# Sliding-window masks of a fused decoder block: a 0/1 product on VectorE in place of an added mask on TensorE

## The diff under test

The mask product of the sliding branch is gone from TensorE. VectorE multiplies the diagonal block of the exponentials by 0 or 1, in its place in the order of scores, and TensorE waits for that product ahead of the tile's diagonal block alone, which is now weighed last of the tile. The semaphore `sel_mul` is called `kept` and counts the products of both branches; the two constant masks become 0/1. The list of units stays as it is. Left out of the diff are three further lines with the new name of the semaphore.

```diff
--- before.py
+++ after.py
@@ -998,8 +998,7 @@
                 if d["br"] == 0:
                     key, mask = self.kcmpT[:, g, :], (0, 512, self.cbf[:, CB_CM + d["tc"] * 512:CB_CM + (d["tc"] + 1) * 512])
                 elif d["br"] == 1:
-                    neg = CB_WS if m < 4 else CB_CS
-                    key, mask = self.KnW[:, g, (i - 4) * 128:(i - 3) * 128], (128 * (m % 4), 128 * (m % 4) + 128, self.cbf[:, neg:neg + 128])
+                    key, mask = self.KnW[:, g, (i - 4) * 128:(i - 3) * 128], None
                 else:
                     key, mask = self.KnS[:, g, i * 128:(i + 1) * 128], None
                 ins = nc.tensor.matmul(bank[b][:, c0:c1], lhsT=key, rhs=self.qnT[:, d["h"], d["tc"] * 512 + c0:d["tc"] * 512 + c1], start=True, stop=True, skip_group_check=True)
@@ -1019,12 +1018,17 @@
                 if first:
                     clear(hd["clr"])
                 if d["br"] == 2:
-                    PE.wait_ge(S("sel_mul"), z)
+                    PE.wait_ge(S("kept"), z)
                 else:
                     PE.wait_ge(S("exp"), z)
                 val = self.vcaug[:, d["g"], :] if d["br"] == 0 else self.VaugW[:, d["i"] - 4, d["g"], :] if d["br"] == 1 else self.VaugS[:, d["i"], d["g"], :]
-                for j in range(d["c0"] // 128, d["c1"] // 128):
+                blocks = list(range(d["c0"] // 128, d["c1"] // 128))
+                if d["br"] == 1:
+                    blocks.append(blocks.pop(blocks.index(d["m"] % 4)))
+                for j in blocks:
                     o0 = (j % 2) * nv
+                    if d["br"] == 1 and j == blocks[-1]:
+                        PE.wait_ge(S("kept"), z)
                     ins = nc.tensor.matmul(bank[hd["banks"][j // 2]][:, o0:o0 + nv], lhsT=self.Pt[z % NPTS][:, j * 128:(j + 1) * 128], rhs=val, start=(first and j % 2 == 0), stop=True, skip_group_check=True)
                 ins.then_inc(*S("pv").tick(z))
             elif kind == "spread":
@@ -1532,7 +1536,14 @@
                         DVE.wait_ge(S(f"em{d['i'] // 4}"), n, 1)
                     DVE.wait_ge(S("exp"), z)
                     p = self.Pt[z % NPTS][:, c0:512]
-                    tt_(out=p, in0=p, in1=self.Em[:, d["i"], c0:512], op=ALU.mult).then_inc(*S("sel_mul").tick(z))
+                    tt_(out=p, in0=p, in1=self.Em[:, d["i"], c0:512], op=ALU.mult).then_inc(*S("kept").tick(z))
+                elif d["br"] == 1:
+                    m = d["m"] % 4
+                    blk = self.Pt[z % NPTS][:, 128 * m:128 * m + 128]
+                    keep = CB_WS if d["m"] < 4 else CB_CS
+                    DVE.wait_ge(S("cbf"), 0)
+                    DVE.wait_ge(S("exp"), z)
+                    tt_(out=blk, in0=blk, in1=self.cbf[:, keep:keep + 128], op=ALU.mult).then_inc(*S("kept").tick(z))
             elif kind == "finish":
                 self.finish(DVE, *u)
             elif kind == "topk":
@@ -1905,8 +1916,8 @@
     first_real = 0 if s == 1 else 1024
     kk = np.arange(128)[:, None]
     qq = np.arange(128)[None, :]
-    cs = np.where(qq < kk, -BIG, 0.0)
-    ws = np.where(qq >= kk, -BIG, 0.0)
+    cs = np.where(qq < kk, 0.0, 1.0)
+    ws = np.where(qq >= kk, 0.0, 1.0)
     tri = np.where(qq >= kk, 1.0, 0.0)
     t_ctx = 1024 + np.arange(TQ)[None, :]
     cc = np.arange(128)[:, None]
```

More of the change, by code:

```diff
@@ L1849, in sp_program @@
                 if n:
-                    SP.wait_ge(S("sel_mul"), P.head[12 * n - 1]["last"])
+                    SP.wait_ge(S("kept"), P.head[12 * n - 1]["last"])
                 for c in range(nt // 4):
@@ L1861, in sp_program @@
                 elif t > 4:
-                    SP.wait_ge(S("sel_mul"), len(P.tile) - 1)
+                    SP.wait_ge(S("kept"), len(P.tile) - 1)
                 elif t > 1:
```

## The program it belongs to

```python
def window_attention(q, k, v, slopes):          # 8 heads, 2 key heads, WINDOW = 512
    ...
    s = einsum('bnqghd,bnkgd->bnghqk', qb, kw) * dh ** -0.5
    dist = t[:, :, None] - spos[:, None, :]
    mask = (dist >= 0) & (dist < WINDOW) & (spos[:, None, :] >= 0)
    s = s - slopes * dist
    p = masked_softmax(s, mask)
    return einsum('bnghqk,bnkgd->bnqghd', p, vw)
```

## Where the time went without the edit

| what | before |
|---|---|
| time, median of 3 runs | 1652.25 us (1651.87 to 1652.59) |
| the profiled execution: its time, its span | 1651.56 us, 1650.3 us |
| TensorE busy (PE) | 1574.6 us, 95% |
| VectorE busy (DVE) | 943.0 us, 57% |
| ScalarE busy (ACT) | 536.2 us, 32% |
| TensorE's share of the chain that ended last | 87% |
| 305 to 342 us (sliding branch, group 1): PE, DVE, ACT busy | 35.16, 19.38, 23.44 of 37 us |
| 393 to 412 us (group 2) | 18.76, 11.29, 12.06 of 19 us |
| 470 to 500 us (group 3) | 29.17, 17.70, 19.22 of 30 us |
| 545 to 572 us (group 4) | 23.78, 20.09, 22.48 of 27 us |

### Its profile

One profiled execution on the slowest core, in us unless ns is written; L12 is line 12 of the kernel. 1 busy time (PEld: TensorE's weight loads), 2 busy tenths in 40 slices (PEclk: granted clock), 3 DMA queues, 4 the chain that ended last, 5 costly groups with the idle time before them and its releaser, 6 DMA issues.

```text
span 1650.3 us, 27926 instructions; the slowest of 8 cores (1647.4 to 1650.3 us)
## 1 busy us (share of the span) xinstructions
PE 1574.6 (95%) x9483; PEld 822.6 (50%) x9650; DVE 943.0 (57%) x1926; ACT 536.2 (32%) x959; POOL 74.0 (4%) x145
## 2 busy tenths in 40 slices
PE   4799999999999889899899999999999999999998
PEld 2466554667666554344434444444444444444444
DVE  3545112456566765334666767776776778654445
ACT  2444134487878885323621111111111110000000
POOL 0000000000000000000000000000000000000000
PEclk9899999999999999999999999999999999999999
DMA  9974264450511699538616454544445444777773
GB/s 210 253 202 66 46 115 77 78 91 23 110 29 23 147 200 222 120 57 136 180 68 103 83 96 77 97 83 87 93 80 99 79 83 89 145 147 167 143 143 105
DMA packets 54647, 183.73 MB, mean 111 GB/s; under 512 B 7792, under 2 KB 23792, under 8 KB 40304
## 3 DMA queue, kind: packets, MB, share of 16 engines
q0 software_dynamic: 19200, 112.37, 39.5%
q1 hardware_dynamic: 35312, 69.58, 14.3%
HBM read 268.53 MB, written 16.91 MB: 173 GB/s over the span
## 4 chain that ended last, share of the span: by engine, by line
PE 87%; DVE 4%; DMA 3%; issue 3%; ACT 2%; SPq 0%; DVEq 0%; ACTq 0%; POOLq 0%
PE pair L1134 17%; PE bank L1134 12%; PE bank L1154 8%; PE pair L1154 7%; PE bank L960 6%; PE bank L907 6%; PE pair L907 6%; PE bank L1058 5%; PE pair L1028 4%; PE bank L1005 3%; PE bank L1118 3%; PE pair L1078 2%; PE pair L1058 2%; DMA arena<-xc 2%; DMA arena<-wblk 2%
## 5 line engine op out<-in xcount | busy, mean ns | idle before, releaser
L1134 PE MATMUL pair<-arena 128*128 128x512 bf16 x1255 | 287.5, 379 | 1.4
L1298 ACT ACTIVATE arena<-bank,arena 128x512 bf16<-128x512 f32 (+3 forms) x402 | 211.3, 587 | 50.8 <-PE bank L1007 24.8
L1134 PE MATMUL bank<-arena 128*128 128x512 bf16 x940 | 218.5, 379 | 1.0
L1134 PEld LDWEIGHTS pair<-arena 128*128 128x128 bf16 x1280 | 125.2, 98 | 151.0
L1641 DVE TENSOR_TENSOR arena<-arena 128x1024 bf16<-128x1024 bf16 (+2 forms) x216 | 127.9, 611 | 69.7 <-PE pair L1154 38.9
L960 PE MATMUL bank<-arena 128*128 128x352 bf16 x768 | 155.2, 313 | 2.3 <-DVE arena L1492 2.1
L1134 PEld LDWEIGHTS bank<-arena 128*128 128x128 bf16 x960 | 93.9, 98 | 113.3
L1154 PE MATMUL bank<-arena 128*128 128x512 bf16 x604 | 137.4, 379 | 0.8 <-DVE arena L1626 0.2
L1154 PE MATMUL pair<-arena 128*128 128x512 bf16 x603 | 137.3, 379 | 0.7
L907 PE MATMUL bank<-arena 128*128 128x512 bf16 (+2 forms) x724 | 123.4, 323 | 4.9 <-DVE arena L1423 1.9
L1028 PE MATMUL pair<-arena 128*128 128x129 bf16 (+1 forms) x1184 | 118.6, 221 | 4.0 <-DVE arena L1535 1.5
(11 more groups left out here) (190 smaller groups left out, 1727.2 us busy)
## 6 DMA issues: line engine op xcount, KB each, us to landing
arena<-wblk POOLq DMA_DIRECT2D x85, 1024.0 KB, 9.6
arena<-xc SPq DMA_DIRECT2D x16, 1024.0 KB, 13.1
arena<-wblk POOLq DMA_DIRECT2D x16, 768.0 KB, 7.7
arena<-wblk POOLq DMA_DIRECT2D x16, 640.0 KB, 7.8
arena<-arena SPq DMA_DIRECT2D x64, 135.0 KB, 4.3
arena<-xq SPq DMA_DIRECT2D x8, 1024.0 KB, 15.3
x<-arena SPq DMA_DIRECT2D x32, 256.0 KB, 2.3
arena<-x SPq DMA_DIRECT2D x32, 256.0 KB, 7.8
```

The source lines that it names most:

```text
L1134: ins = nc.tensor.matmul(bank[b], lhsT=lhs[:, q, :], rhs=rhs[:, q, :], start=(k in (0, 1, 3, 5) and q == 0), stop=(q == 7), skip_group_che ...
L1298: ins = act(out=self.Pt[z % NPTS][:, c:e], in_=bank[b][:, c:e], func=AF.Exp, bias=self.biasT[:, bc:bc + 1])
```

## Forecast, written ahead of the run

TensorE was taken as the bound where the change acts, busy in nearly all of each sliding stretch. The terms -7 + 16 - 1 = +8 us gave 1660 us, with 1652 to 1667 in 8 of 10.

## Timing with the edit

Slower: a run takes 2.8% more time than it did.

The changed kernel is slower: 1703.07 us median (1679.32 to 1703.98) against 1652.06 us of the kernel before on the same chip, ratio 1.0276 with a 95% interval of 1.0209 to 1.0342. In three of its four executions some cores took about 24 us longer than the others; in the profiled one, the only one of them with a trace, these cores ran TensorE at about 0.8 of its clock from 735 to 900 us. The fourth execution took 1679.32 us, and measured again on another chip the same kernel took 1680.51 us against 1652.12 us, ratio 1.0166 (1.0148 to 1.0185). So the change costs about 28 us where all cores keep their clock; the 24 us beyond that did not come in the repeat, and what brought them is open.

A forecast was written before the change was run, and what follows sets the result against it.

The forecast's parts named there:

- the sign: Whole kernel: slower, chance 0.78; faster had 0.12 and within 0.2% had 0.10.
- the mechanism: Sliding branch: VectorE works its queue in order, the top-k stands ahead of most sliding tiles, so TensorE stalls for products.
- the sum: Whole kernel: -7 us for masks removed, +16 us of stalls, -1 us, giving +8 us, so 1660 us.
- The four waits behind the top-k: Sixth sliding tile in each of four groups: TensorE stalls about 4 us for a product queued behind the top-k, 16 us.
- The later heads: Later heads of the attention: a finish holding VectorE can add a microsecond or two.
- The saving on TensorE: Sliding stretches: 128 mask products removed at about 0.056 us each, 7.2 us saved if nothing else waits.
- The win-back: Last of the four groups: its stall may win back some in TensorE's idle time there, -1 us in the sum.

## Afterwards

### Why the prediction had the sign and the mechanism, and missed the size

The forecast was slower, 1660 us with a range of 1652 to 1667. Where all cores kept their clock the changed kernel took 1679 to 1681 us, 28 us over the kernel before in place of 8. (The median of 1703 us has 24 us more, from a lowered clock on some cores after the attention; they did not come again in a repeat, and their cause is open.)

**The main cause is the place in VectorE's queue.** TensorE weighs the diagonal block of a sliding tile only when VectorE has multiplied it, and that product stands behind the finishes of earlier heads and the top-k. In the changed kernel TensorE waits 21.9 us for these products in fifteen places, where before it waited for none. With the finishes of two branches cut to one small operation, and all products and waits kept, these waits came to 0.3 us and the kernel took 1647.88 us against 1680.51 us. The top-k was left as it was there, 2.4 us long: it holds the products up because it starts late, behind the finishes of the compressed heads. Some of the 32.6 us may be the work that shorter finishes take off VectorE; that was not measured apart.

**The step that failed is the sum.** It was -7 us for the masks, +16 us for four stalls and -1 us won back, +8 in all. It left out three costs: waits at the later heads, 8.0 us; VectorE's added load, 4.9 us; the low clock after waits, about 4 us. And it put the saving at 7 us where 3.9 us came.

**The four waits behind the top-k: right.** The forecast was a stall of about 4 us in each of four groups, 16 us in all, on the sixth tile of the first sliding head. Measured: 3.74, 3.67, 3.41 and 3.12 us, 13.9 us, on that tile. The queue of one engine against the times of another, read from two timelines, was enough for that.

**The later heads: named, but not in the sum.** The prediction gave "a microsecond or two" for finishes that hold VectorE and then added nothing for them. There are eleven such waits, 8.0 us. In the one followed closely, the finish of a sliding head, with a gated unit of the convolution behind it, holds VectorE for 2 us (339.9 to 341.9 us in group 1 after the change), and TensorE waits 1.52 us. Every sliding head ends with a finish, not only the first of a group.

**The saving on TensorE: too large.** It was put at 128 masks x 0.056 us = 7 us, from the spacing of two starts. With mask, product and wait all left out, the kernel was only 3.9 us faster than before. The difference was not lost after the attention, which itself became only 3.1 to 4.1 us shorter; why is open.

**Two terms were missing from the sum.** VectorE's products delay its other work even when nobody waits for them: made into a spare buffer, they cost 4.9 us (1652.67 against 1647.81 us). And after each of the long waits TensorE's granted clock was at 0.50 (1.2 GHz) for 3 to 7 us; with the waits filled by idle products the clock stayed at 1.00, and the kernel took 24.2 us more than before in place of 28.4, so the low clock cost about 4 us. The Trainium skill, "TensorE: Matmul & The Clock Gate", Part 1, says that TensorE's clock is gated down when the engine has been idle; the trace agrees, 1.00 before such a wait and 0.50 after it.

**The win-back does not show.** One microsecond was taken off because TensorE had idle time in the last group. That group has the same long wait, 3.12 us, and four more; on core 5 it took 55.4 us from the end of that tile's weighing to the last weighing, against 52.9 us before.

The sum by these terms: -3.9 (masks) + 4.9 (load) + 21.5 (waits, in the repeat of the changed kernel) + 4.2 (clock) = 26.7 us of the 28.4 us measured in the repeat; 1.7 us stay unassigned. The terms are differences of whole kernels, but for the waits, which are those of one core's trace, and they may overlap a little.

**A half measure helped in part.** With the first head of each group back on added masks, 32 tiles of 128, the kernel still took 1668.90 us, 17.2 us over the kernel before: the long waits went, and seventeen of up to 1.4 us (15.9 us) came at the heads behind. Other places of the top-k and the finishes in VectorE's list were not tried.

### What to carry to other kernels

Before you move an operation from a busy engine to one with room on average, ask what the new engine is doing at that moment: look at what stands ahead of the operation in program order, for every place where it is made, and compare its end with the start of the operation that will wait. Count such places over the whole branch, not only at the worst one. If the operation must go there, shorten or move what stands ahead of it; undoing it for the first users alone passed much of the backlog to the next here.

### What was not expected of the hardware

Waits of 3.1 to 3.7 us left TensorE at half clock for 3 to 7 us each, and yet that cost little here. With one more such stretch there were some 24 us at 0.50; if TensorE had been the limit all that time, half of it, 12 us, would have been lost (an estimate). Filling the waits gave about 4 us back, and in three of the four groups a new wait of about 0.7 us stood behind the filled one.

The second surprise is the clock of 0.81 in the first measurement, which is neither of the two levels. Two cores in the same stretch of the same execution (columns as in the stretches of 5 us above), core 5 and then core 1:

```profile
740.00:800.00 60.00, 60.00 (x266) 26.68 (x264) 16.47 (x37) 19.65 (x34) 2.64 (x5) 0.81 0.43 80
...
740.00:800.00 60.00, 60.00 (x315) 28.60 (x314) 19.66 (x42) 21.11 (x36) 3.49 (x7) 1.00 0.56 101
```

Both are busy throughout; core 5 gets 266 products done where core 1 gets 315. In that execution cores 4 and 5 spanned 1701 us and the other six 1674.0 to 1677.8 us.
